# Starting the mixed attention inside the last value block of a two-part transformer kernel

### What is the reference?

```python
h = rms_norm_2(x, g_mix)
qa, ka, va, qd, kd, vd = jnp.split(h @ w_in, splits, axis=-1)
qa, ka = apply_rope(qa, cos, sin), apply_rope(ka, cos, sin)     # 512 and 128 columns
out_a = sliding_window_sink_attention(qa, ka, va, sinks)        # window 128
qd, kd = apply_rope(qd, cos, sin), apply_rope(kd, cos, sin)     # 512 and 512 columns
od = differential_attention(qd, kd, vd, lam)                    # softmax(c=0) - lam * softmax(c=1), causal
out_b = rms_norm_2(od, g_diff) * (1 - lam_init)
x = x + jnp.concatenate([out_a, out_b], axis=-1) @ w_out
```

### What was edited?

- The weight blocks come in another order, so that the differential queries and keys are tiles 0 to 7, the sliding queries 8 to 11.
- The sliding value is multiplied as a tile with features on the partitions (as the key) and then turned by four transposes; ScalarE copies it to `va`.
- The cosine product of the turning goes from GpSimd to VectorE (3 tiles behind each of blocks 3, 4 and 5, 2 behind 6, 2 behind 7), `swapped` has 8 buffers for 4.
- `vector_final1` is called behind blocks 6 (3 tiles) and 7 (5 tiles), for 3 (2 tiles) and 4 (6 tiles).
- Scores of step 0 are put ahead of block 8 and those of step 1 between its two tiles, in PSUM banks 4 to 7; weights of these steps lie in a buffer of their own (`f_early`).

```diff
         def bank(n, i, e):
+            if n < EARLY_F:
+                return 4 + 2 * i + e
...
+            def first_scores():
+                pe.wait_ge(r_turned, 4)
+                pe.wait_ge(va_ready, 1)
+                scores(0)
+            def rest():
+                pe.wait_ge(f_mx, 2 * EARLY_F)
+                turn(0)
+                scores(2)
+                turn(1)
+                scores(3)
+                values(0)
+                scores(4)
+                values(1)
+                for m in range(5, NF):
+                    scores(m)
                     turn(m - 3)
...
-            tensor_linear_T(pe, b["in"], 6, h_hi, h_lo, ready=ready("mix2"), root="mix2")
-            blk = b["in"] + 6
-            tensor_block_T(pe, blk, blk % 2, h_hi, h_lo, S, tiles=(0,))
-            tensor_block_N(pe, blk, blk % 2, VALUES_A)
-            tensor_block_N(pe, blk + 1, (blk + 1) % 2, WHOLE)
-            tensor_block_N(pe, blk + 2, blk % 2, WHOLE)
-            pe.wait_ge(tile_free, 4 + 2 * b["out"])
-            pe.wait_ge(r_turned, 12)
-            last = tensor_mixed(pe)
+            tensor_linear_T(pe, b["in"], 7, h_hi, h_lo, ready=ready("mix2"), root="mix2")
+            tensor_block_N(pe, b["in"] + 7, (b["in"] + 7) % 2, WHOLE)
+            pe.wait_ge(tile_free, 4 + 2 * (b["in"] + 7))
+            for t in range(QT):
+                mm = pe.transpose(ps[:, 4, P * t:P * t + P], va_T[:, P * t:P * t + P], ident[:, :])
+            mm.then_inc(va_turned, 1)
+            first_scores, second_scores, mixed_rest, last = tensor_mixed(pe)
+            first_scores()
+            tensor_block_N(pe, b["in"] + 8, (b["in"] + 8) % 2, WHOLE, inner=second_scores)
+            mixed_rest()
...
+            scalar_linear(act, b["in"], 8, root="mix2", between=between)
+            value_copy(act)
+            next_split(act, "scalar", b["in"] + 8, 0, 0)
+            expo(0)
+            expo(1)
+            mixed_rest()
...
-                                   3: vector_final1(0, 2), 4: vector_final1(2, KT - 2)})
+                                   3: vector_cosines(0, 3), 4: vector_cosines(3, 3), 5: vector_cosines(6, 3)})
...
             vector_linear(dve, b["in"] + 6, 1, ka_va)
-            vector_linear(dve, b["in"] + 7, 2, to_N(dve, vd))
-            vector_mixed(dve)
+            vector_cosines(9, 2)(dve)
+            vector_final1(0, 3)(dve)
+            vector_linear(dve, b["in"] + 7, 1, to_N(dve, vd))
+            vector_cosines(11, 2)(dve)
+            vector_final1(3, KT - 3)(dve)
+            first, second, mixed_rest = vector_mixed(dve)
+            blk = b["in"] + 8
+            next_split(dve, "vector", blk, 0, 0)
+            first()       # largest(0), inverse(0)
+            dve.wait_ge(tile_done, 2 * blk + 1)
+            to_N(dve, vd)(0, 1, 0, 2 * (blk % 2)).then_inc(tile_free, 1)
+            second()      # largest(1), combine(0), inverse(1)
+            dve.wait_ge(tile_done, 2 * blk + 2)
+            to_N(dve, vd)(0, 1, 1, 2 * (blk % 2) + 1).then_inc(tile_free, 1)
+            mixed_rest()
...
         def pool_turn(pool, first, n):
             for k in range(first, first + n):
                 pool.wait_ge(r_swapped, k + 1)
-                pool.tensor_tensor(swapped[:, k % 4, :], swapped[:, k % 4, :], sinT[:, :], ALU.mult).then_inc(r_parts, 1)
-                pool.tensor_tensor(inp[:, k, :], inp[:, k, :], cosT[:, :], ALU.mult).then_inc(r_parts, 1)
-                pool.wait_ge(r_parts, 2 * k + 2)
-                pool.tensor_tensor(inp[:, k, :], inp[:, k, :], swapped[:, k % 4, :], ALU.add).then_inc(r_turned, 1)
+                pool.tensor_tensor(swapped[:, k % 8, :], swapped[:, k % 8, :], sinT[:, :], ALU.mult).then_inc(r_sines, 1)
+                pool.wait_ge(r_sines, k + 1)
+                pool.wait_ge(r_cosines, k + 1)
+                pool.tensor_tensor(inp[:, k, :], inp[:, k, :], swapped[:, k % 8, :], ALU.add).then_inc(r_turned, 1)
```

More of the change, by code:

```diff
@@ L146, in build_program @@
         rope_t = place("rope_t", [P, 2, S], at=NOFF)
-        angle = place("angle", [P, 2, S], at=OOFF + 8 * KB)
-        rope_i = place("rope_i", [P, S], I32, at=OOFF + 12 * KB)
-        swapped = place("swapped", [P, 4, S], at=OOFF)
+        angle = place("angle", [P, 2, S], at=OOFF + 26 * KB)
+        rope_i = place("rope_i", [P, S], I32, at=OOFF + 30 * KB)
+        swapped = place("swapped", [P, 8, S], at=OOFF)
         inp = place("inp", [P, 13, S], at=AOFF)
@@ L155, in build_program @@
         od = place("od", [P, 4, S], at=AOFF + 40 * KB)
+        va_T = place("va_T", [P, S], at=AOFF + 40 * KB)
+        f_early = place("f_early", [P, 2, 2, 5 * P], at=OOFF + 16 * KB)
         f_probs = place("f_probs", [P, 4, 2, 5 * P], at=HOFF)
@@ L210, in build_program @@
         trig_v, trig_a = sem("trig_v"), sem("trig_a")
-        r_swapped, r_parts, r_turned = sem("r_swapped"), sem("r_parts"), sem("r_turned")
+        r_swapped, r_sines, r_cosines, r_turned = sem("r_swapped"), sem("r_sines"), sem("r_cosines"), sem("r_turned")
         f_s, f_mx, f_low, f_bias, f_snk, f_p, f_den, f_rc, f_scaled, f_a, f_t, f_c0, f_c1, f_pv, f_hi, f_lo = (sem("f_" + n) for n in (
             "s", "mx", "low", "bias", "snk", "p", "den", "rc", "scaled", "a", "t", "c0", "c1", "pv", "hi", "lo"))
+        va_turned, va_ready = sem("va_turned"), sem("va_ready")
         d_od, d_squared, d_summed, d_std, d_rstd, d_scaled, d_turned, d_hi, d_lo = (sem("d_" + n) for n in (
@@ L456, in tensor_block_T, with tensor_block_N @@
                     tensor_root(pe, root)
-        def tensor_block_N(pe, blk, par, plan):
+        def tensor_block_N(pe, blk, par, plan, inner=None):
             a_hi, a_lo = (m_hi, m_lo) if plan is MEMORY else (h_hi, h_lo)
@@ L462, in tensor_block_N @@
             for j, parts in plan:
+                if inner is not None and j == 1:
+                    inner()
                 pe.wait_ge(tile_free, 2 * blk + j + 1)
@@ L472, in build_program @@
         MEMORY = [(j, [(j, 0, BLK, 0)]) for j in (0, 1)]
-        VALUES_A = [(1, [(t, P, P, t * P) for t in range(QT)])]
         def ready(name, split=0):
@@ L950, in build_program, with weights_of @@
         ND, NF = 8, 16
+        DIFF_Q = (0, 1, 4, 5)
+        EARLY_F = 2
+        def weights_of(n):
+            return f_early[:, n, :, :] if n < EARLY_F else f_probs[:, n % 4, :, :]
         def bank(n, i, e):
+            if n < EARLY_F:
+                return 4 + 2 * i + e
             if n < ND:
@@ L981, in scores @@
             def scores(n):
+                if n == 4:
+                    pe.wait_ge(r_turned, 8)
                 if n == ND:
@@ L985, in scores @@
                     t, at, k0, w = part(n, i)
-                    if n <= ND:
+                    if n == EARLY_F:
+                        pe.wait_ge(tile_free, 4 + 2 * b["out"])
+                    elif n <= ND:
                         wait(pe, f_mx, 2 * (n - 1) + i + 1)
@@ L992, in scores @@
                         if n < ND:
-                            q, k = inp[r, 4 + n // 2, P * t:P * t + P], inp[r, 8 + n // 2, 0:w]
+                            h = n // 2
+                            q, k = inp[r, DIFF_Q[h], P * t:P * t + P], inp[r, DIFF_Q[h] + 2, 0:w]
                         else:
                             p = n // 2 - 4
-                            q, k = inp[r, p, P * t:P * t + P], ka_dup[r, p // 2, k0:k0 + w]
+                            q, k = inp[r, 8 + p, P * t:P * t + P], ka_dup[r, p // 2, k0:k0 + w]
                         at = bank_at(n, i)
@@ L1010, in turn @@
                         at = block_at(n, j, t)
-                        mm = pe.transpose(flat[:, (4 + e) * S + P * m:(4 + e) * S + P * m + P], f_probs[:, n % 4, e, at:at + P],
+                        mm = pe.transpose(flat[:, (4 + e) * S + P * m:(4 + e) * S + P * m + P], weights_of(n)[:, e, at:at + P],
                                           ident[:, :])
@@ L1046, in turn_diff @@
                 mm.then_inc(d_turned, 1)
-            for m in range(NF):
-                scores(m)
-                if m >= 3:
-                    turn(m - 3)
[L1052 to L1058, removed]
+            def first_scores():
[13 more added lines that the diff above has]
+                    scores(m)
+                    turn(m - 3)
+                    if m >= 6:
+                        values(m - 4)
+                    if m >= NF - 2:
+                        turn_diff(m - NF + 2)
+                turn(NF - 3)
+                values(NF - 4)
+                pe.wait_ge(f_mx, 2 * NF)
             def second():
@@ L1066, in third @@
                 values(NF - 2)
-            return {6: second, 0: third, 3: lambda: values(NF - 1)}
+            return first_scores, lambda: scores(1), rest, {6: second, 0: third, 3: lambda: values(NF - 1)}
         def scalar_mixed(act):
@@ L1079, in expo @@
                     for e in (0, 1):
```

(76 more changed lines are left out.)

### What did one profiled run look like?

One profiled execution on the slowest core, in us unless ns is written; L12 is line 12 of the kernel. 1 busy time (PEld: TensorE's weight loads), 2 busy tenths in 40 slices (PEclk: granted clock), 3 DMA queues, 4 the chain that ended last, 5 costly groups with the idle time before them and its releaser, 6 DMA issues.

```text
span 2073.8 us, 26138 instructions
## 1 busy us (share of the span) xinstructions
PE 1999.1 (96%) x10448; PEld 1633.1 (79%) x10448; DVE 1056.0 (51%) x1448; ACT 780.6 (38%) x1170; POOL 250.4 (12%) x324
## 2 busy tenths in 40 slices
PE   7999999999999899999999999999799999999997
PEld 5876788888888766778888888877689778888885
DVE  5347553434454777755443435666674355343344
ACT  4126432322332316654232324555652333232231
POOL 0010000000002205530000000095600300000000
PEclk9999999999999999999999999999999999999998
DMA  5220122222224330002222222221124122222221
GB/s 193 101 82 1 61 102 102 84 99 101 95 88 142 134 110 2 2 21 102 102 82 101 101 101 82 107 81 52 42 102 163 41 82 99 85 101 101 101 84 59
DMA packets 29555, 181.00 MB, mean 87 GB/s; under 512 B 4688, under 2 KB 5840, under 8 KB 8848
## 3 DMA queue, kind: packets, MB, share of 16 engines
q1 hardware_dynamic: 27072, 173.47, 23.6%
q0 software_dynamic: 1952, 6.03, 1.0%
q10 hardware_dynamic: 432, 0.11, 0.0%
HBM read 172.78 MB, written 2.10 MB: 84 GB/s over the span
## 4 chain that ended last, share of the span: by engine, by line
PE 88%; DVE 6%; ACT 3%; issue 1%; POOL 1%; DMA 0%; DVEq 0%; ACTq 0%
PE ps L434 25%; PE ps L435 25%; PE ps L436 25%; PE ps L1275 2%; PE ps L1311 2%; PE ps L1292 2%; DVE w_lo L420 1%; PE ps L686 1%; PE ps L672 1%; ACT w_hi L415 1%; DVE x_res L381 1%; ACT leftT L737 1%; DVE f_probs L1127 1%; PE ps L835 1%; PE ps L813 1%
## 5 line engine op out<-in xcount | busy, mean ns | idle before, releaser
L434 PE MATMUL ps<-h_hi,w_hi 128*128 128x512 f32 x1264 | 497.5, 394 | 19.1 <-DVE h_lo L281 11.6
L415 ACT ACTIVATE w_hi<-w_raw 128x2048 fp32r<-128x2048 f32 x160 | 305.6, 1910 | 518.4 <-PE ps L436 510.5
L435 PE MATMUL ps<-h_lo,w_hi 128*128 128x512 f32 x1264 | 494.0, 391 | 0.0
L436 PE MATMUL ps<-h_hi,w_lo 128*128 128x512 f32 x1264 | 494.0, 391 | 0.0
L420 DVE TENSOR_TENSOR w_lo<-w_raw,w_hi 128x2048 fp32r<-128x2048 f32 x160 | 369.7, 2311 | 182.3 <-ACT w_hi L415 182.0
L434 PE MATMUL ps<-o_hi,w_hi 128*128 128x512 f32 x1024 | 400.8, 391 | 6.8 <-DVE o_lo L917 2.5
L435 PE MATMUL ps<-o_lo,w_hi 128*128 128x512 f32 x1024 | 399.2, 390 | 0.0
L436 PE MATMUL ps<-o_hi,w_lo 128*128 128x512 f32 x1024 | 399.0, 390 | 0.0
L434 PEld LDWEIGHTS ps<-h_hi,w_hi 128*128 128x128 f32 x1264 | 238.6, 189 | 72.0 <-issue 17.6
L435 PEld LDWEIGHTS ps<-h_lo,w_hi 128*128 128x128 f32 x1264 | 238.6, 189 | 50.3 <-issue 1.2
L436 PEld LDWEIGHTS ps<-h_hi,w_lo 128*128 128x128 f32 x1264 | 238.5, 189 | 50.0
(11 more groups left out here) (282 smaller groups left out, 2032.7 us busy)
## 6 DMA issues: line engine op xcount, KB each, us to landing
w_raw<-in_wstream SPq DMA_DIRECT2D x160, 1024.0 KB, 4.8
x_res<-in_xT SPq DMA_DIRECT2D x4, 512.0 KB, 7.5
out_T<-x_res SPq DMA_DIRECT2D x8, 256.0 KB, 2.1
e_cmp<-kv_nat POOLq DMA_DIRECT2D x8, 128.0 KB, 6.9
k_slc<-kv_nat POOLq DMA_DIRECT2D x8, 128.0 KB, 2.7
k_win<-kv_nat POOLq DMA_DIRECT2D x8, 128.0 KB, 7.2
mem_in<-in_memT POOLq DMA_DIRECT2D x1, 1024.0 KB, 5.1
e_cmp<-kv_nat POOLq DMA_DIRECT2D x8, 127.8 KB, 7.1
```

Source lines behind the costliest of these rows:

```text
L415: act.activation(w_hi[:, par, :, :], w_raw[:, par, :, :], ACT.Copy).then_inc(hi_ready, 1)
L434: pe.matmul(o, l_hi, r_hi, start=first, stop=False)
L435: pe.matmul(o, l_hi, r_lo, start=False, stop=False)
L436: return pe.matmul(o, l_lo, r_hi, start=False, stop=last)
```

### How fast was the old version?

| What | Value |
|---|---|
| median of 3 runs | 2076.18 us |
| the profiled execution, its time and its span | 2075.61 us, 2073.8 us |
| TensorE, VectorE, ScalarE, GpSimd busy | 96%, 51%, 38%, 12% |
| block 7 of "in", tile 1 evacuated from | 1412.38 us |
| block 8 of "in", tile 1 evacuated from | 1423.90 us |
| start of the first scores | 1424.64 us |
| first matmul of the projection out | 1482.87 us |
| TensorE busy in 1424 to 1430 / 1430 to 1436 / 1460 to 1472 | 3.45 of 6 / 4.29 of 6 / 6.39 of 12 us |
| VectorE busy in 1436 to 1448 / 1448 to 1460 | 11.65 / 11.37 us of 12 |
| matmul 128x512 at granted clock 1.00 | one begins every 0.23 us |
| `largest` of 512 / 384 / 256 columns (L1127) | 685 / 552 / 420 ns |
| exp, columns 512 / 128 (L1080), and its accumulator read | 716 / 390 ns, and 191 ns |

### Faster or slower?

The kernel needs nearly the same time, 0.2% less.

The changed kernel takes 2072.02 us (median of 15 runs, 2070.72 to 2075.16), the kernel before 2076.69 us beside it (15 runs). The ratio is 0.998, with a 95% interval of 0.9974 to 0.9987: about 4.7 us faster.

The account below looks back on a forecast made before the run. TensorE was to bound the kernel to block 8's end, then the VectorE, ScalarE and TensorE chain. 10.4 us less and 5.7 more made 4.7 us faster: 2071.5 us, 8 times in 10 between 2066 and 2076.5.

Parts of the forecast that it names:

- The front: Ahead of block 7: sliding value as wide matmuls saves 5.3 us, late split's wait and slow matmuls 5.1; together 10.4 less.
- The moved cosines: Behind block 7: two cosines counted in VectorE's work before scores 1; no gain of their own.
- The wait inside block 8: After tile 0 of block 8, done after 8.5 us, TensorE waits 1.5 to 3 us for VectorE before scores 1.
- VectorE's work ahead of the scores of step 1: Behind block 7: two cosines, five placements (0.7 us each, more beside GpSimd), split and largest of step 0, 10 to 11.5 us.
- The low clock: Around block 8: TensorE waits twice and its clock falls; 8 us more lost gives about 2081 us; slower by over 0.2%: 0.08.
- The last evacuation behind the reciprocal: Behind block 7: last evacuation of `vd` stands behind step 1's reciprocal, which waits for four exps, 2.9 us with reads.
- the largest of step 2: In the mixed attention: put at 21 to 22 us behind block 7, where it was at 18.
- The values of step 0: In the mixed attention: begin about 28 us behind block 7, before 24.0, with scores 4 still to do.
- the give-back: Behind block 7: the early start's later values of step 0 give back 5 to 6 us, 5.7 in the sum.

### Why was the prediction right in the sum, and where its steps missed?

**The outcome.** 4.7 us faster were forecast and 4.7 measured. The main cause: the stage's front was shortened by two things, the sliding value as one wide tile (alone 2072.11 us, 4.1 less) and the placements taken away from ahead of the split of block 6 (alone 2072.35 us, 3.9 less). All parts of the change but the early start bring 9.7 us (2066.56 for 2076.23), and the early start gives 5.4 back (2071.98 against 2066.54 for a kernel with neither the early start nor the five placements behind block 7; without the early start the place of these makes no difference, 2066.54 against 2066.56).

**The front, 10.4 us forecast.** Both pieces were right: the wait of 3.48 us and the matmuls 0.43 us apart behind it were gone, and the value turned from 10.9 us into a wide tile and 0.60 us of transposes. Counted from a wait inside the stage's first tile that all kernels share, the first matmul of block 7 comes 5.3 us earlier with the turned value alone and 5.1 with the late placement alone, together the 10.4. With all parts it comes 11.3 us earlier, and block 7 is done 11.4 us earlier. The Trainium skill, "TensorE: Matmul & The Clock Gate", Part 1, says that the clock has two levels and that a cold array starts matmuls N / 1.2 GHz apart. The 0.43 us between wide matmuls (N = 512) in the kernel before, beside 0.22 to 0.23 at granted clock 1.00, agrees with that.

**The moved cosines, put at nothing.** The prediction gave them no gain of their own. The last 0.9 us of the front go with a wait ahead of block 5, 0.41 us in the kernel before and 0.70 with late placement alone, which the changed kernel does not have. That wait came from ScalarE, which made the block's high part late because it stood waiting for GpSimd to free one of four `swapped` buffers. The change takes a product off GpSimd and doubles the buffers; the two were not tested apart. Medians point the same way: all parts without the early start (9.7 us) less the two timed alone (3.9 and 4.1) leave 1.7 us for cosines, buffers and the order of heads together.

**The wait inside block 8, 1.5 to 3 us forecast: too small.** The mechanism was right, as the kernel with the five placements moved behind the attention shows: no wait, and 2068.03 us, 4.0 less. The size was off: TensorE waited 4.00 us (3.97 in a second profiled execution). VectorE's work ahead of the scores of step 1 was put at 10 to 11.5 us behind block 7, and they began 12.7 us behind it (1402.35 to 1415.02). The term that was mis-sized is the placement, "0.7 us each, more beside GpSimd"; five took 6.50 us, the first of them beside GpSimd's last turns, and 3.39 us after the attention. The kernel before had shown 1.78 us beside GpSimd already. The Trainium skill, "GPSIMD Engine Reference", section 1, says that GpSimd shares its memory interfaces with VectorE, and names contention with VectorE instructions that read two inputs there; a placement reads two tensors from that memory, and these times agree.

**The low clock, left out of the sum.** The prediction named it only as the way to a slower kernel (the time given there does not come out of its terms: 8 us on top of 2071.5 are 2079.5, not 2081). It came: granted clock 0.79 and 0.81 in the two stretches around the wait, the scores of step 1 in 2.51 us for 1.35, and a dozen narrow matmuls 0.21 us apart for 0.12. That is about 1.2 and 1.2 us; the scores and values behind the second wait cost 0.6 and 1.1 more (1.93 and 2.41 us for 1.35 and 1.28).

**The last evacuation behind the reciprocal: this step failed.** It was said to stand behind step 1's reciprocal, as if it had to wait for it. The reciprocal ran at 1422.51, and VectorE then waited 2.22 us for TensorE to finish the tile; the evacuation began at 1424.90. Even with the wait of 4.00 us gone the reciprocal (at 1416.57) came before the tile was done, and VectorE waited 0.94 us. Block 8 was late because TensorE was.

**What the chain did instead.** Behind block 8 TensorE waited 2.54 us for the combine of step 1, which the new order puts behind the largest of step 2. That largest, forecast 21 to 22 us behind block 7, began 24.5 us behind it. The wait of 2.54 us stayed with the placements moved away, and with it the low clock behind it. The values of step 0, forecast 28 us behind block 7, began 29.7 us behind it (1402.35 to 1432.09; 28.8 in the second execution), against 24.8 without early start, where scores of step 4, 1.35 us, were also done.

**So the early start itself is worth nothing here.** Even without its backlog (2068.03) the kernel is no faster than without the early start (2066.56). It moves two scores of 1.35 us ahead of the end of block 8, where TensorE is full, to fill a time behind it in which TensorE idled 4.5 us in all before the scores of step 6. With the early start it idled 7.8 us in the same stretch of work, and 3.8 with the placements moved away: 0.7 us of idle time were won, and scores of 1.35 us that took 2.50 us at the low clock lost more.

**Why the total still came out.** By the traces both sizes were too small, and the errors pull opposite ways. The front gave 11.4 us for 10.4. From the end of block 7 to the scores of step 6 the changed kernel took 37.1 and 36.0 us in its two profiled executions, for 28.5 in the kernel before: 8.6 and 7.5 us more, where 5.7 were forecast. Without the early start and with the placements last it was 29.1, only the 0.6 us of the transposes more. Estimated from medians the sizes lie nearer to the forecast: 9.7 and 0.6 make 10.3 us of front, 5.4 and 0.6 make 6.0 given back. That the sum meets 4.7 so closely is in part luck, for the give-back was put together from a wrong step, an undersized wait and an omitted clock term.

### What carries over to other kernels?

Before starting a chain early inside another block, add up what the engine that serves its first wait has already queued, at its price beside its neighbours (here 1.3 us on average for a placement, where one alone took 0.68), and move free-floating work such as a final scaling behind the chain. Work started early on the bounding engine only pays if it removes more idle time than it adds; test the early start apart from the other parts, since here it took back over half of what the others bring. To compare sizes between traces, count from an instruction that all the kernels share: here single executions reached the stage up to 1.6 us apart. Where TensorE waits in a dense stretch, look for the low clock behind the wait and count both.

### What did the runs show of the hardware that was not expected?

The low clock did not take a long wait. Without the early start TensorE fell to it after idle times of 1.18 and 0.71 us among scores (2.51 us for 1.35 at 1419.43), while the nearly identical program with the five placements behind the attention kept 1.35 us through the same idle times (0.88, 1.18 and 0.71 us) and fell only at 1454.39, behind 3.04 us of idle, where eight transposes took 1.94 us. One and the same program differs too: the changed kernel took 2.51 us for the scores of step 1 in one profiled execution and 1.57 us in the other, behind waits of 4.00 and 3.97 us. The same order of work is therefore granted different clocks in different executions, and spans of single profiled executions of these kernels (2063.4 and 2065.5 us with medians of 2066.56 and 2066.54) must not be compared to the microsecond.
